# Cutting sixteen GpSimd subtractions into eight row-wise instructions each, beside a softmax on VectorE

## What was changed

POOL's `split(c)` for the chunks 7 to 22 becomes eight instructions, one per k-row of 256 columns. Each of them counts `w_split` up by 1; the one instruction of the other twelve chunks counts it up by 8. PE's wait is for eight times the former value, that is, for the whole chunk as before. No other engine's program is changed.

```diff
+SPLIT_BY_ROWS = range(7, 23)
...
             def split(c):

                 pool.wait_ge(w_high, c + 1)
-                nc.gpsimd.tensor_tensor(w_lo[c % RING], w_raw[c % RING], w_hi[c % RING].bitcast(F32), ALU.subtract
-                                        ).then_inc(w_split, 1)
+                raw, hi, lo = w_raw[c % RING], w_hi[c % RING].bitcast(F32), w_lo[c % RING]
+                n = DT if c in SPLIT_BY_ROWS else 1
+                for i in range(n):
+                    k = slice(i * DT // n, (i + 1) * DT // n)
+                    nc.gpsimd.tensor_tensor(lo[:, k], raw[:, k], hi[:, k], ALU.subtract).then_inc(w_split, DT // n)
...
                 if k0 == 0:
-                    pe.wait_ge(w_split, c + 1)
+                    pe.wait_ge(w_split, DT * (c + 1))
```

## The computation

```python
z = h @ w_in                       # q, k, v of mixer A; q, latent, indexer of mixer B; two gates
oa = sliding_window_attention(...) # 16 heads, window 128, sinks, ALiBi
ob = top128_attention(...)         # indexer picks 128 keys per query, 16 heads
m = sigmoid(ga) * (oa @ w_branch_a) + sigmoid(gb) * (ob @ w_branch_b)
h = layernorm(alpha * h + m @ w_out)
h = layernorm(alpha * h + moe(h))  # 32 experts, each token to two
```

## Where the time went without the edit

| what | value |
|---|---|
| median of 3 runs | 932.16 us (929.84 to 935.01) |
| profiled execution, span from first to last instruction | 931.5 us |
| time that the page shows around the span | none; the median is 0.66 us above it |
| PE busy | 778.6 us, 84% of the span |
| DVE busy | 381.1 us, 41% |
| ACT busy | 304.3 us, 33% |
| POOL busy | 221.0 us, 24% |
| mean granted TensorE clock | 0.901 of full speed |

### One profiled run, no edit

How to read it: one execution, slowest core, us unless ns; L and a number is a source line. 1 busy time by engine, 2 the same in 40 slices (tenths; PEclk the granted TensorE clock), 3 DMA queues, 4 the chain that set the end, 5 groups by cost and what they waited for, 6 DMA issues and landing times.

```text
span 931.5 us, 11648 instructions
## 1 busy us (share of the span) xinstructions
PE 778.6 (84%) x4314; PEld 543.9 (58%) x4314; DVE 381.1 (41%) x915; ACT 304.3 (33%) x660; POOL 221.0 (24%) x162
## 2 busy tenths in 40 slices
PE   5999988898999888898999997497778888878920
PEld 5858865565666655667887676254444445545510
DVE  2159669888455566635112345411011011110136
ACT  5363245564555444454410311211111111111213
POOL 5413422201422211113860000211011010110047
PEclk9999998999999899998999996599888897988975
DMA  7212322110322111114323917399999999999363
GB/s 235 91 46 82 115 75 69 59 51 29 113 91 69 46 46 46 46 45 187 131 91 135 402 72 293 123 363 371 390 369 389 371 392 377 361 383 382 87 207 134
DMA packets 60076, 171.49 MB, mean 184 GB/s; under 512 B 7104, under 2 KB 35776, under 8 KB 47744
## 3 DMA queue, kind: packets, MB, share of 16 engines
q1 hardware_dynamic: 54944, 153.35, 45.2%
q0 software_dynamic: 5088, 17.57, 5.8%
HBM read 153.59 MB, written 17.30 MB: 183 GB/s over the span
## 4 chain that ended last, share of the span: by engine, by line
PE 54%; DMA 26%; DVE 10%; ACT 4%; POOL 2%; issue 2%; SPq 1%; DVEq 0%; POOLq 0%; ACTq 0%
PE psum L707 32%; DMA expert_rows<-gate_a_T 25%; DVE arena L1261 4%; PE psum L695 4%; PE psum L777 3%; PE psum L802 2%; PE psum L921 2%; PE psum L827 2%; PE psum L689 2%; PE psum L745 1%; PE psum L941 1%; DVE mx L1246 1%; PE psum L792 1%; POOL arena L643 1%; ACT gate_a_T L1143 1%
## 5 line engine op out<-in xcount | busy, mean ns | idle before, releaser
L707 PE MATMUL psum<-arena,arena 128*128 128x512 f32 x1344 | 345.8, 409 | 7.7 <-DVE arena L1279 3.4
L707 PEld LDWEIGHTS psum<-arena,arena 128*128 128x128 f32 x1344 | 252.9, 194 | 76.7 <-issue 16.9
L554 POOL TENSOR_TENSOR arena<-arena,arena 128x2048 fp32r<-128x2048 f32 x28 | 129.9, 4640 | 327.5 <-ACT arena L958 327.4
L921 PE MATMUL psum<-arena,gate_a_T 128*64 128x256 f32 x1024 | 127.6, 404 | 1.5 <-ACT gate_a_T L1130 1.5
L941 PE MATMUL psum<-arena,gate_a_T 128*64 128x512 f32 x256 | 83.7, 785 | 48.8 <-ACT gate_a_T L1143 44.3
L921 PEld LDWEIGHTS psum<-arena,gate_a_T 128*64 128x64 f32 x1024 | 90.6, 150 | 55.9 <-issue 29.6
L1420 DVE COPY gate_a_T<-psum 128x128 f32<-128x128 f32 x32 | 9.3, 292 | 208.2 <-PE psum L933 208.2
L1143 ACT ACTIVATE gate_a_T<-psum 128x512 f32<-128x512 f32 x32 | 19.1, 597 | 222.5 <-DMA expert_rows<-gate_a_T 210.2
L1261 DVE TENSOR_SCALAR arena<-arena,mx 128x192 f32<-128x192 f32 (+4 forms) x128 | 67.3, 583 | 1.7
L958 ACT ACTIVATE arena<-arena 128x2048 fp32r<-128x2048 f32 x28 | 53.4, 1908 | 43.4 <-DMA arena<-in_w_branch_b_dram 28.0
L1037 ACT ACTIVATE arena<-arena,negm 128x192 f32<-128x192 f32 (+4 forms) x128 | 62.7, 495 | 10.1 <-DVE negm L1250 9.8
(11 more groups left out here) (202 smaller groups left out, 811.7 us busy)
## 6 DMA issues: line engine op xcount, KB each, us to landing
arena<-in_w_gate_dram SPq DMA_DIRECT2D x32, 1024.0 KB, 17.6
arena<-in_w_up_dram SPq DMA_DIRECT2D x32, 1024.0 KB, 21.8
arena<-in_w_down_dram SPq DMA_DIRECT2D x32, 1024.0 KB, 24.3
arena<-in_w_in_dram SPq DMA_DIRECT2D x20, 1024.0 KB, 5.1
expert_rows<-gate_a_T SPq DMA_DIRECT2D x64, 128.0 KB, 14.9
expert_rows<-arena POOLq DMA_DIRECT2D x9, 512.0 KB, 3.1
arena<-in_x_dram SPq DMA_DIRECT2D x8, 512.0 KB, 6.4
arena<-in_w_branch_a_dram SPq DMA_DIRECT2D x4, 1024.0 KB, 5.2
```

The costliest lines, as they stand in the source:

```text
L554: nc.gpsimd.tensor_tensor(w_lo[c % RING], w_raw[c % RING], w_hi[c % RING].bitcast(F32), ALU.subtract).then_inc(w_split, 1)
L707: ins = nc.tensor.matmul(ps, wp[:, k, col:col + P], xp[:, k, :], start=k == 0 and p == 0, stop=k == DT - 1 and p == 2)
L921: ins = nc.tensor.matmul(psum[CAP * g:CAP * g + CAP, 2 + s % 2, 0:FF], xgT[s % 2][:, k, :], ex_gu[slot][:, g, k, :], start=k == 0, stop=k ...
```

## A guess before measuring

PE's projection matmuls carry a third of the span, the expert weights' DMA a quarter, DVE's multiplications 4%. Terms: -17.4 - 15.7 + 3.0 - 1.0 = -31.1 us on 931.5, plus 0.7 to the median: 901 us, range 890 to 917.

## On the chip

The edit saved 3.8% of the run time.

The changed kernel takes 896.18 us (median of 4 runs, 895.68 to 896.43) against 932.26 us of the kernel before beside it (929.84 to 935.01): a ratio of 0.962, 95% interval 0.959 to 0.965. The forecast was 901 us, with a range of 890 to 917. The profiled execution has a span of 894.4 us, 37.1 less than before; its time was 896.29 us, so the median lies 1.8 us above the span, not 0.7 as the sum had it.

The account below looks back on a forecast made before the run.

Parts of the forecast that it names:

- The collision: DVE's multiplications L1261 stand until POOL's whole split instruction ends; seven places cost 37.3 us, 21.6 idle and 15.7 low clock.
- The boundary: Between POOL instructions that follow at once, a waiting DVE instruction goes in, then POOL's next: the engines alternate.
- rival 1: POOL keeps its turn through all eight pieces, so multiplications wait 6 us instead of 4.6; about 945 us, chance 0.06.
- Rival 3: DVE, once in, keeps its turn for all its multiplications, so PE waits for nothing at chunks 10 to 12; 894 us, chance 0.12.
- the pair at 921.46: Two POOL L659 instructions took 5.62 us instead of 4.7, read as DVE going in between them.
- The k-row: One POOL piece of 256 columns takes 0.76 us, 0.21 of it fixed; bounds 0.57 and 1.20 us.
- rival 2: A row takes nearer 1.2 us, or the clock still falls at chunks 10 to 12; 907 to 917 us, chance 0.18.
- B: Chunks 17 to 20: two multiplications end 2.0 us after the split's start or earlier; PE's 11.9 us wait goes to about 0.
- The low clock: Seven stretches at granted clock 0.50 after PE's long waits, 34.0 us in all, go to 1.00: -15.7 us.
- Second meetings: Longer POOL splits of chunks 13 to 20 meet L1250 and the following item's multiplications: 3 us added.
- Chunk 21: Its split at 416.33 delays the first of DVE's sixteen L1279; ending earlier, it gains PE about 1 us.

Follow-up runs that it names:

- the halves: Chunks 7 to 22 subtracted in two POOL instructions of 1024 columns each, not eight: 917.39 us, ratio 0.986 to the kernel before.
- The filled waits: Kernel before plus 13 useless 128x512 matmuls on PE ahead of the transposes of each of the seven waiting items: 918.92 us, ratio 0.987.
- the nine chunks: Changed kernel, but by rows only in chunks 7, 8, 9, 13 to 16, 21, 22, the others in one instruction: 925.44 us, ratio 0.994.

## Looking back

### Why the prediction was right, point by point

**The collision.** Right. DVE's multiplications and POOL's subtraction exclude each other, moving POOL's away removes the wait, and it is the order of coming that counts. The Trainium skill (SBUF — State Buffer, Who interferes with whom) says so of DVE instructions in a 2-port mode or with two SBUF inputs, that whoever issues first gets the shared ports for the whole instruction. The traces agree: 0.88 against 5.12 us for the same four multiplications, and 0.96 us for a TENSOR_TENSOR of four columns. That the multiplications run in a 2-port mode no row shows.

**The boundary.** Right, and with it rival 1 falls: at the first A item DVE's four multiplications went in after the first four pieces of 256 columns (2.70 us), though the seven behind the first carry no wait. Rival 3 falls by the halves' 5.25 us. One of the readings behind it was wrong: at 446.93 DVE came first and the first L599 waited for it (2.83 us by itself, the second 2.40), so that place shows no boundary, and the forecast rested on the pair at 921.46 alone. The Trainium skill's rule that consecutive Pool instructions are no barrier between its cores (GPSIMD Engine Reference, Instruction dispatch) did not keep DVE out in any run here.

**The k-row.** 0.76 us was put down, and rival 2's 1.2 us falls. The source view has a median of 0.73, and eight pieces take 5.57 us, 0.70 each:

```profile
L559 POOL TENSOR_TENSOR arena<-arena,arena x140: 712/732/4622, 8.0 to 450.9; 128x256 fp32r<-128x256 f32 x128, 128x2048 fp32r<-128x2048 f32 x12
```

With 0.09 us a turn for DVE's own part 0.85 was counted, which was too much: A's four ended 2.9 us after the split's start, not 3.4, so PE's wait is 0.84 us, not 1.4. That is 1.7 us of the difference.

**B.** PE's wait goes to nothing: right. The way there was partly wrong: at chunks 17 and 18 the first multiplication runs ahead of the split, so one row is waited for, not two (1.23 us at 294.57). At chunks 19 and 20 they end 1.9 us after the split's start, as counted.

**The low clock.** Right that it goes, and with it the other half of rival 2; -15.7 us is what the profile of before had. The filled waits give 11 to 13 us, and the profiles of the halves and of the nine chunks show that a like wait is not always followed by a low clock.

**Second meetings.** This term was wrong: 3 us were added, and some 1 us came, not where it was put. With -21.6 + 2.5 us of waiting and -15.7 of clock the attention stage should fall by 34.8; it fell by 33.9. In B the multiplications of the items behind are slowed (1.10 us at 299.97, where 0.75 is the free time), but PE's own work covers them: none of its waits is there. In A new waits of PE came, 0.99 us at 135.56 and three of 0.17 to 0.19 us: by the lists its waits for all multiplications fell from 12.6 + 11.9 to 7.1 us, by 17.4. That this is the forecast's number is luck, as that counted the seven places alone, with 1.4 us left at three. The new waits are made up for by a low clock at the stage's start (0.57 from 129.6 to 133.6 before, 1.00 from 130.0 to 134.0 after), which the change was not meant to touch and which most of the other profiles have again.

**Chunk 21.** 1 us was expected, and the branch stage lost 1.8: PE waits 2.3 instead of 3.4 us there and the low clock lasts for 3.4 instead of 6.8 us. The low clock had not been counted. The first L1283 takes 1.2 us, over the 0.7 to 1 expected.

In sum -31.1 us were forecast and -37.1 measured on the span. Of the 6.0 between them, 1.7 are from the rows, some 2 from the second meetings, 0.8 from chunk 21, and 1.4 from stages that the change does not touch (2.0 less in the expert stage, 0.6 more in the others). The forecast's own test, an attention stage at least 24 us shorter, is met with 33.7 (151.19 to 385.69).

### What to carry to other kernels

When a DVE instruction now and then ends together with a POOL instruction beside it, and takes many times its usual time, look whether the two exclude each other. It helped as much here to let POOL begin 1 to 2 us later (895.7 us) as to cut its work up (896.2 us). When DVE comes second, each of its instructions waits for a piece: four of them gained next to nothing from two or four pieces, and 2.4 us from eight. And a 3 us wait of PE can cost twice its length, when the clock is low for 3.4 to 6.8 us after it; it was not so after every such wait.

### What the runs showed that was not expected

A single POOL instruction that comes while DVE runs a row of two-operand subtractions does not get a turn between them. In the kernel with chunk 21 delayed, the split starts at 390.33 and stands until all of DVE's L1283 are through. POOL's timeline, then DVE's and PE's:

```profile
390.33 9.12 POOL L558 TENSOR_TENSOR arena<-arena,arena 128x2048 fp32r<-128x2048 f32 x1 [23.98 <-DVE arena L1283]
...
385.29 9.72 DVE L1283 TENSOR_TENSOR arena<-arena,arena 128x512 fp32r<-128x512 f32 x16 [10.10 <-ACT arena L1088]
...
399.51 0.73 PE L711 MATMUL psum<-arena,arena 128*128 128x512 f32 x2 [0.62 <-POOL arena L558]
```

It takes 9.12 us instead of 4.6: DVE's row ends at 395.01, and 4.4 us later POOL's instruction ends. PE waits 0.62 us for it. The 6.09 us of one split in the kernel before is of the same kind: it starts at 428.80, and DVE's L1279 end at 430.42. In the changed kernel the first piece of chunk 22 meets the same. Both, POOL and then DVE:

```profile
428.80 6.09 POOL L554 TENSOR_TENSOR arena<-arena,arena 128x2048 fp32r<-128x2048 f32 x1 [7.96 <-ACT arena L958]
...
425.52 4.90 DVE L1279 TENSOR_TENSOR arena<-arena,arena 128x512 fp32r<-128x512 f32 x8
...
395.35 2.78 POOL L559 TENSOR_TENSOR arena<-arena,arena 128x256 fp32r<-128x256 f32 x1 [5.59 <-ACT arena L962]
...
390.83 6.70 DVE L1283 TENSOR_TENSOR arena<-arena,arena 128x512 fp32r<-128x512 f32 x11
```

The piece takes 2.78 us instead of 0.73 and ends 0.6 us after DVE's row. So the alternation was seen where POOL's pieces were already running behind one another; why a first POOL instruction gets no turn in a row of DVE's is open.
